# Two level products, the first branch product and the gated rows of a hybrid mixer, moved on the matmul queue

## The chip, the cores and the metric

The kernel runs on one core of a Trainium2 chip. The metric is the device time of one execution in microseconds (us). Matmuls run on TensorE (PE in the rows, its weight loads PEld), elementwise work on VectorE (DVE) and ScalarE (ACT), a few decay terms on GpSimd (POOL), and the weight loads are issued from the queue of SyncE (SP). The engines run side by side and meet at semaphores; each takes its own instructions in program order.

## The reference

The program is two transformer blocks in a row on 256 tokens of width 1024, two layers each, in float32. The part that the change touches is the mixer of the second block, which runs twice, once for each of its layers:

- `proj = h @ w_in` with 5632 columns, split into a linear-recurrence branch (HGRN2: queries, forget gates, values, output gate; 4 heads of 128), a stick-breaking attention branch (queries, keys, values; 8 heads of 64) and two gates of width 1024.
- HGRN2: `o_t = S_t^T q_t` with `S_t = diag(f_t) S_(t-1) + k_t v_t^T`; the result is root-mean-square normalised per head and multiplied with `silu` of its output gate.
- Stick-breaking: `o_t = sum over s<t of sigmoid(z_ts) prod(1 - sigmoid(z_tj)) v_s`.
- `y = sigmoid(ga) * (o_a @ w_branch_a) + sigmoid(gb) * (o_b @ w_branch_b)`, and the mixer gives `y @ w_out`.

After the first mixer comes a dense feed-forward layer, after the second a mixture of 8 experts, two per token.

## The kernel before

The 256 tokens are two tiles of 128 (`M = 2`). A float32 weight is split into a high part (rounded by ACT) and a low part (DVE's difference), and a product is three matmuls: high by high, high by low, low by high. The columns of `w_in` are cut into 22 halves of 256. Halves 0 to 7 give transposed outputs (`half_T`, banks by the ring `me.p`), halves 8 to 21 natural ones (`half_natural`, ring `me.a`, 24 matmuls for each of the two token tiles). For each half ACT rounds the weights to `wmh`, DVE makes the low part (L2534), and PE waits for both (`parts`).

PSUM has 8 banks. A `Ring` is a list of banks with two semaphores, one counted up by PE when a bank is filled, one by its reader when it is free again; `claim` takes the next bank and waits until its last reader is done. `drained(ring)` lets PE wait until everything filled in this ring has been read. `me.v` has banks 0, 1, 2; `me.v2`, which counts on the same semaphores, has 0 and 1 while bank 2 belongs to the attention outputs (`me.o`).

What PE does in a mixer, in the order of its queue, written out by hand:

1. Half 0, first 128 columns, one token tile after the other; then `roots()`, four small matmuls that spread the row norms into bank 5 (L1191), and the wait until DVE has copied them to `rrow` (L2565); then the rest of half 0 (L1179 to L1181) and halves 1 to 7.
2. The loop of 14 natural halves (L1242, index `i`). Behind some halves stand attention scores, the sums of kept logarithms (L1226 to L1229) and values (L1236, L1237), and, by `LEVEL_AT`, one level product of HGRN2 each (L1139, 16 small matmuls): the recurrence is done over block sizes 1, 2, 4 to 64 and 128, and for each DVE first gathers the product before (L2645), scales two factors (L2632, L2633) and reports `level_ready` (L2689). The product of block size 128 (L1131) is the last; DVE copies it to `sx` (L2639).
3. Three waits for the rings `me.v2`, `me.a` and `me.o` (L1264 to L1266), and then the stick-breaking branch product in four parts of 8 matmuls each (`branch_b`, L667): tokens 0, columns 0 to 511; then the two HGRN2 outputs (L1279, L1281); then the other three parts.
4. Eight transposes of the normalised, gated HGRN2 rows `oa` (L1291); ACT rounds them to `oah` (L1920), DVE makes `oal` (L2746), and the HGRN2 branch product (L1314 to L1316) waits for both.
5. `turn_sum` (L1302) transposes the sum of the branches, which DVE has gated and added (L2717, L2764), and the output projection follows.

DVE's order in steps 3 and 4 is: gate part (0, 0) of the stick-breaking product, copy the two HGRN2 outputs (L2724), normalise and gate them (L2728 to L2739, the last reports `oa_ready`), gate the other parts, then `oal`, then the low parts of the first two halves of `w_out`. The slot of the stick-breaking branch's weights is released when its last part is done, and SP then loads the second tile of `w_out` into it.

Of the kernel before, what the change touches and what calls it, by code (L numbers as in the profile page):

```python
# [23 lines left out]
P = 128  # L24
S = 256
M = S // P
D = 1024
# [44 lines left out]

LEVEL_AT = {1: 0, 3: 1, 4: 2, 6: 4, 7: 8, 9: 16, 10: 32, 12: 64, 13: 128}
HEAD_AT = {i + 4: i for i in range(SH)}

# [75 lines left out]
class Ring:  # L153
# [12 lines left out]
    def take(self, eng):  # L166

        self.n += 1
        eng.wait_ge(self.filled, self.n)
        return self.banks[(self.n - 1) % len(self.banks)]  # L170


def weight_plan():
# [54 lines left out]
def build(nc, A, out, dbg=None):  # L228
    plan, order = weight_plan()
    ctx = ExitStack()  # L230
    with ctx:
# [123 lines left out]
        with ExitStack() as st:  # L355
# [19 lines left out]
            sgb = sbuf("sgb", [P, M, D], stack=st)  # L375
            oa = sbuf("oa", [P, M, 512], stack=st)
            oah = sbuf("oah", [P, 4, S], F32R, stack=st)
            obT = sbuf("obT", [P, 4, S], stack=st)
# [27 lines left out]
        ps = ctx.enter_context(nc.psum_tensor("ps", [P, 8, 512], F32))  # L406
# [14 lines left out]
        v_filled, v_read = sem("v_filled"), sem("v_read")  # L421
# [91 lines left out]
        def tile_view(key, k, w, store=raw):  # L513
            return store[:, plan[key][0], 0:k * w].rearrange("p (k n) -> p k n", k=k)
# [42 lines left out]
        def arrived(eng, key):  # L557
            s, f = plan[key]
            eng.wait_ge(slot_full[s], 16 * (f + 1))
# [55 lines left out]
        def _(pe):  # L615
            me = Side(pe)
            mm, tr = nc.tensor.matmul, nc.tensor.transpose
# [12 lines left out]
            def drained(ring):  # L630

                pe.wait_ge(ring.read, ring.n)
# [17 lines left out]
            def released(key, ring):  # L650

                freed[key] = (ring.filled, ring.n)
# [9 lines left out]
            def product(ring, key, m, src, w=512, kc=KD, c0=0):  # L662

                wv = tile_view(key, kc, max(w, D) if kc == 4 else w)
                b = ring.claim(pe)
                for k in range(kc):
                    t = mm(ps[:, b, 0:w], src[:, k, m * P:(m + 1) * P], wv[:, k, c0:c0 + w], start=(k == 0), stop=(k == kc - 1))  # L667
                t.then_inc(ring.filled, 1)

            def natural(b, wh_, wl_, ks=range(KD), tokens=range(M)):  # L670


                for m in tokens:
                    for k in ks:
                        o, ms = ps[:, b, m * HW:(m + 1) * HW], slice(m * P, (m + 1) * P)
                        mm(o, uh[:, k, ms], wh_[:, k, :], start=(k == 0 and m == 0), stop=False)  # L676
                        mm(o, uh[:, k, ms], wl_[:, k, :], start=False, stop=False)  # L677
                        t = mm(o, ul[:, k, ms], wh_[:, k, :], start=False, stop=(k == KD - 1 and m == M - 1))  # L678
                return t
# [61 lines left out]
            for f in range(KD):  # L741
                me.see(xr_ready)
                b = me.a.claim(pe)
                for i in range(2):
                    t = mm(ps[:, b, i * S:(i + 1) * S], gw[:, i * KD + f, :], xr[:, f, :], start=True, stop=True)
# [5 lines left out]
            for c in range(4):  # L751
# [5 lines left out]
                b = me.y.claim(pe)  # L757
                for k in range(KD):
# [3 lines left out]
                    t = mm(o, lo[:, k, c * P:(c + 1) * P], xa[:, k, :], start=False, stop=(k == KD - 1))  # L762
# [189 lines left out]
            for j in range(4):  # L952
                b = me.v.claim(pe)
                for i in range(4):
                    t = tr(ps[:, b, i * R:(i + 1) * R], xc[0:R, (4 * j + i) * P:(4 * j + i + 1) * P], const[0:R, 0:R])
# [8 lines left out]
            b = me.a.claim(pe)  # L964
            for kv in range(2):
                arrived(pe, ("cmp", kv))
                w1 = tile_view(("cmp", kv), 16, CH)
                for l in range(16):
                    t = mm(ps[0:NG * NCMP, b, kv * CH:(kv + 1) * CH], xcT[:, kv, l, :], w1[:, l, :],
                           start=(l == 0), stop=(l == 15))  # L970
# [7 lines left out]
            b = me.a.claim(pe)  # L978
# [8 lines left out]
            b = me.v.claim(pe)  # L987
            for g in range(NG):
                for hc in range(2):
                    mm(ps[0:NCMP, b, g * HD:(g + 1) * HD], h1T[:, hc, g * NCMP:(g + 1) * NCMP], w2[:, 0, hc, :],  # L990
                       start=(hc == 0), stop=(hc == 1))
# [134 lines left out]
            def level_product(lv):  # L1126
                me.see(level_ready)
                if lv == 128:
                    b = me.v2.claim(pe)
                    for h in range(HH):  # L1130
                        t = mm(ps[:, b, h * P:(h + 1) * P], t2[:, h, 0:P], t2[:, h, P:S], start=True, stop=True)  # L1131
                    t.then_inc(v_filled, 1)
                    return
                ks, qs = (kk, qh) if lv == 0 else (t2, t2)
                for hp in range(2):
                    b = me.v2.claim(pe)
                    for a in range(2):
                        for m in range(M):
                            t = mm(ps[:, b, (a * M + m) * P:(a * M + m + 1) * P], ks[:, 2 * hp + a, m * P:(m + 1) * P],  # L1139
                                   qs[:, 2 * hp + a, m * P:(m + 1) * P], start=True, stop=True)  # L1140
                    t.then_inc(v_filled, 1)
# [9 lines left out]
            def mixer(layer):  # L1151
# [33 lines left out]
                def roots():  # L1185


                    me.see(diag_made)
                    b = me.r.claim(pe)
                    for m in range(M):  # L1190
                        t = mm(ps[:, b, m * P:(m + 1) * P], C("one"), rdiag[:, m, :], start=True, stop=True)  # L1191
                    t.then_inc(r_filled, 1)
                    drained(me.r)

                def half_natural(ring, q):

                    wh_, wl_ = parts(q)
                    natural(ring.claim(pe), wh_, wl_).then_inc(ring.filled, 1)
                    half_used[layer, q] = (ring.filled, ring.n)

                q = 0
# [37 lines left out]
                        t.then_inc(o_filled, 1)  # L1239


                for i in range(HALVES):  # L1242
                    j, c = divmod(i, 2)
                    half_natural(me.a, 8 + i)
                    if c == 1:
                        released(tiles[REST[j]], me.a)
                    h = HEAD_AT.get(i, SH if i > 11 else -1)
                    if i == min(HEAD_AT) - 1:
                        pe.wait_ge(before_ready, layer + 1)
                        sb_scores(0)  # L1250
                    if h >= 0 and i <= max(HEAD_AT) + 1:
                        if h + 1 < SH:
                            sb_scores(h + 1)
                        if h < SH:
                            if h:
                                sb_values(h - 1)
                            sb_keep(h)
                        elif h:
                            sb_values(h - 1)
                    if i in LEVEL_AT:  # L1260
                        if LEVEL_AT[i] == 0:
                            drained(me.p)
                        level_product(LEVEL_AT[i])
                drained(me.v2)  # L1264
                drained(me.a)
                drained(me.o)  # L1266
                me.v.n = me.v2.n
                arrived(pe, ("branch", layer, 1))

                def branch_b(m, half):  # L1270
                    product(me.v, ("branch", layer, 1), m, obT, w=512, kc=4, c0=half * 512)

                branch_b(0, 0)

                for m in range(M):
                    b = me.v.claim(pe)
# [5 lines left out]
                    t.then_inc(v_filled, 1)  # L1282
                branch_b(0, 1)
                branch_b(1, 0)
                branch_b(1, 1)
                released(("branch", layer, 1), me.v)
                me.see(oa_ready)
                for m in range(M):
                    b = me.q.claim(pe)
                    for k in range(4):  # L1290
                        t = tr(ps[:, b, k * P:(k + 1) * P], oa[:, m, k * P:(k + 1) * P], ident)  # L1291
                    t.then_inc(oa_turned, 1)

                def turn_sum(half):

# [737 lines left out]
        def _(dve):  # L2033
# [23 lines left out]
            def low_out(site, q):  # L2057

                me.see(mh_ready)
                v.tensor_tensor(out_view(site, q, raw_low), out_view(site, q), out_high(site, q)[:].bitcast(F32),  # L2060
                                ALU.subtract).then_inc(ml_ready, 1)
# [492 lines left out]
            def mixer(layer):  # L2554
# [152 lines left out]

                low_branch(0)
                collect(len(levels) - 1, 128)
                me.v.n = me.v2.n  # L2710
                low_branch(1)


                def gated_branch(dst, m, half):
                    cs = slice(half * 512, half * 512 + 512)
                    b = me.v.take(dve)
                    return v.tensor_tensor(dst[:, m, cs], ps[:, b, :], dst[:, m, cs], ALU.mult).then_inc(v_read, 1)  # L2717
# [20 lines left out]
                link(v.reciprocal(small[:, 32:40], small[:, 24:32]))  # L2738
                v.tensor_tensor(o8, o8, small[:, 32:40].unsqueeze(2).to_broadcast([P, 8, P]), ALU.mult).then_inc(oa_ready, 1)  # L2739
                gated_branch(sgb, 1, 0)  # L2740
                gated_branch(sgb, 1, 1)
                for m in range(M):
                    b = me.q.take(dve)
                    me.see(oah_ready)
                    ms = slice(m * P, (m + 1) * P)
                    v.tensor_tensor(oal[:, :, ms], ps[:, b, :].rearrange("p (k t) -> p k t", k=4), oah[:, :, ms].bitcast(F32),  # L2746
                                        ALU.subtract).then_inc(oal_ready, 1)
                low_out(2 + layer, 0)
                low_out(2 + layer, 1)

# [548 lines left out]
```

## Time and profile before

| | |
|---|---|
| time, median of 3 runs | 2362.54 us (2361.96 to 2364.03) |
| profiled execution | 2363.0 us, span 2361.4 us |
| busy PE / PEld / DVE / ACT / POOL | 98% / 82% / 72% / 58% / 4% of the span |
| chain that ended last | PE 94%, DVE 3%, ACT 1%, issue 1%, DMA 1% |
| granted TensorE clock, mean | 0.993 of full speed |
| first mixer, second mixer | about 685 to 905 us, about 1149 to 1375 us |
| expert stage | about 1376 to 2361 us |

A row of the timeline gives the start in us, the time from the first start to the last end in us, the engine, the line, what it writes and reads, and the count; in brackets stands how long the engine was idle before and what released it. Matmuls are pipelined: one starts before the one before it has ended, and the ends are modelled.

### The profile page before, as it was taken

The numbers are of one execution on the slowest core, as the hardware profiler recorded it, in microseconds if no ns is written. First come the engines' busy times: TensorE is split into PE (matmuls) and PEld (weight loads), VectorE is DVE, ScalarE is ACT, GpSimd is POOL, SyncE is SP. The second block draws the span as 40 slices with busy tenths as digits, with TensorE's granted clock in tenths as the row PEclk, the third lists the DMA queues.
The fourth block names the chain that finished last, engine by engine and source line by source line (L and its number), as shares of the span: only waits on it lengthen the run. The fifth ranks groups of instructions, "written<-read, shape, count | busy, mean of one in ns | idle before, by whom it ended". The sixth has DMA issues, their size and how long they took to land.

```text
span 2361.4 us, 31652 instructions
## 1 busy us (share of the span) xinstructions
PE 2308.6 (98%) x12274; PEld 1946.2 (82%) x12274; DVE 1698.5 (72%) x1612; ACT 1376.8 (58%) x1253; POOL 100.3 (4%) x111
## 2 busy tenths in 40 slices
PE   7999999999999999999999989999999999999998
PEld 6978857888889978888899788888888888888886
DVE  6655555655556776455666668888888898989897
ACT  4633314553446855433567457777777777777775
POOL 0000020000001100000011001000000000000020
PEclk9999999899999999999999999999999999999999
DMA  6555345155435336455243389999999999999992
GB/s 219 184 209 213 143 138 191 51 214 213 175 115 182 109 108 248 162 195 213 94 166 108 138 319 414 393 387 371 380 377 391 368 391 368 390 368 384 375 387 120
DMA packets 204633, 588.63 MB, mean 249 GB/s; under 512 B 9164, under 2 KB 17552, under 8 KB 204544
## 3 DMA queue, kind: packets, MB, share of 16 engines
q1 hardware_dynamic: 197696, 564.28, 64.3%
q0 software_dynamic: 6656, 23.04, 2.6%
q8 instruction: 64, 1.05, 0.2%
q14 instruction: 25, 0.20, 0.0%
q10 hardware_dynamic: 192, 0.05, 0.0%
HBM read 573.19 MB, written 14.16 MB: 249 GB/s over the span
## 4 chain that ended last, share of the span: by engine, by line
PE 94%; DVE 3%; ACT 1%; issue 1%; DMA 1%; ACTq 0%; DVEq 0%
PE ps L1406 9%; PE ps L1405 9%; PE ps L1407 9%; PE ps L782 8%; PE ps L784 8%; PE ps L783 8%; PE ps L1445 4%; PE ps L1444 4%; PE ps L1446 4%; PE ps L667 4%; PE ps L677 3%; PE ps L676 3%; PE ps L678 3%; PE ps L659 2%; PE ps L1179 1%; PE ps L1180 1%
## 5 line engine op out<-in xcount | busy, mean ns | idle before, releaser
L2072 DVE TENSOR_TENSOR more_low<-more_parts,high_parts 128x2048 fp32r<-128x2048 f32 x192 | 432.0, 2288 | 35.3 <-ACT high_parts L1514 34.3
L1514 ACT ACTIVATE high_parts<-more_parts 128x2048 fp32r<-128x2048 f32 x192 | 364.5, 1918 | 101.3 <-PE ps L1446 51.8
L1405 PE MATMUL ps<-high_parts,xmh 128*128 128x512 f32 x896 | 352.8, 394 | 2.4 <-issue 2.4
L1407 PE MATMUL ps<-high_parts,xml 128*128 128x512 f32 x896 | 349.4, 390 | 0.0
L2072 DVE TENSOR_TENSOR raw_low<-raw,high_parts 128x2048 fp32r<-128x2048 f32 x144 | 324.1, 2288 | 27.8 <-ACT high_parts L1514 27.8
L1514 ACT ACTIVATE high_parts<-raw 128x2048 fp32r<-128x2048 f32 x144 | 275.8, 1920 | 93.2 <-PE ps L1407 49.8
L1641 ACT ACTIVATE wh<-raw 128x4096 fp32r<-128x4096 f32 (+1 forms) x57 | 196.8, 3452 | 190.0 <-PE ps L784 176.8
L2250 DVE TENSOR_TENSOR wl<-raw,wh 128x4096 fp32r<-128x4096 f32 (+1 forms) x57 | 239.3, 4197 | 71.7 <-ACT wh L1641 71.7
L782 PE MATMUL ps<-wh,xh 128*128 128x512 f32 (+1 forms) x632 | 244.2, 386 | 3.1 <-issue 2.5
L784 PE MATMUL ps<-wh,xl 128*128 128x512 f32 (+1 forms) x632 | 239.9, 380 | 0.0
L783 PE MATMUL ps<-wl,xh 128*128 128x512 f32 (+1 forms) x632 | 239.7, 379 | 0.0
L1406 PE MATMUL ps<-more_low,xmh 128*128 128x512 f32 x576 | 224.5, 390 | 0.0
L1405 PEld LDWEIGHTS ps<-high_parts,xmh 128*128 128x128 f32 x896 | 168.3, 188 | 38.4 <-issue 2.6
L677 PE MATMUL ps<-raw_low,uh 128*128 128x256 f32 x704 | 198.1, 281 | 0.0
L1407 PEld LDWEIGHTS ps<-high_parts,xml 128*128 128x128 f32 x896 | 168.3, 188 | 36.0
L1444 PE MATMUL ps<-high_parts,hh 128*128 128x512 f32 x448 | 175.5, 392 | 2.9 <-DVE hl L2921 1.5
L1446 PE MATMUL ps<-high_parts,hl 128*128 128x512 f32 x448 | 174.4, 389 | 0.0
L782 PEld LDWEIGHTS ps<-wh,xh 128*128 128x128 f32 x632 | 119.1, 188 | 25.7 <-issue 3.3
L784 PEld LDWEIGHTS ps<-wh,xl 128*128 128x128 f32 x632 | 119.0, 188 | 23.0
L783 PEld LDWEIGHTS ps<-wl,xh 128*128 128x128 f32 x632 | 119.2, 189 | 21.0
L677 PEld LDWEIGHTS ps<-raw_low,uh 128*128 128x128 f32 x704 | 132.9, 189 | 0.1
L2534 DVE TENSOR_TENSOR raw_low<-raw,wmh 128x2048 fp32r<-128x2048 f32 x44 | 104.4, 2372 | 34.4 <-ACT wmh L1831 33.4
(555 smaller groups left out, 4464.7 us busy)
## 6 DMA issues: line engine op xcount, KB each, us to landing
more_parts<-in_moe_w_gate SPq DMA_DIRECT2D x78, 1024.0 KB, 5.3
more_parts<-in_moe_w_up SPq DMA_DIRECT2D x66, 1024.0 KB, 7.2
raw<-in_moe_w_down SPq DMA_DIRECT2D x64, 1024.0 KB, 6.3
more_parts<-in_moe_w_down SPq DMA_DIRECT2D x48, 1024.0 KB, 6.7
raw<-in_moe_w_up SPq DMA_DIRECT2D x46, 1024.0 KB, 5.3
raw<-in_w_in SPq DMA_DIRECT2D x22, 2048.0 KB, 8.1
raw<-in_f_w_in SPq DMA_DIRECT2D x20, 2048.0 KB, 8.5
raw<-in_moe_w_gate SPq DMA_DIRECT2D x34, 1024.0 KB, 6.7
```

The source lines that it names most:

```text
L677: mm(o, uh[:, k, ms], wl_[:, k, :], start=False, stop=False)
L782: mm(ps[:, bank, 0:n], xa, a, start=(begin and k == 0), stop=False)
L783: mm(ps[:, bank, 0:n], xa, l, start=False, stop=False)
L784: return mm(ps[:, bank, 0:n], xb, a, start=False, stop=(end and k == last))
L1405: mm(o, xmh[:, k, :], hi[:, cs], start=(k == 0), stop=False)
L1406: mm(o, xmh[:, k, :], lo[:, cs], start=False, stop=False)
L1407: t = mm(o, xml[:, k, :], hi[:, cs], start=False, stop=(k == KD - 1))
L1444: mm(o, ha[:, hs], hi[:, cs], start=(p == 0 and i == 0 and cc == 0), stop=False)
L1446: t = mm(o, hb_[:, hs], hi[:, cs], start=False, stop=(p == 3 and c == 3))
L1514: fn(part_high(j), part_raw(j), ACT.Copy).then_inc(hi_done, 1)
L2072: v.tensor_tensor(part_low(j), part_raw(j), part_high(j).bitcast(F32), ALU.subtract).then_inc(lo_done, 1)
L2250: v.tensor_tensor(wl[:, kind, 0:n], raw[:, plan[name][kind][0], 0:n], wh[:, kind, 0:n].bitcast(F32), ALU.subtract).then_inc(wl_full[kind], 1)
```

## The change

It has five parts, all in the mixer, and all but the number of waits leave the instructions as they are:

- The wait for the copy of the row norms (`drained(me.r)`) moves from `roots()` to the start of the loop of natural halves.
- The level products at `i` = 4 and `i` = 7 (`LEVEL_BETWEEN`) are no longer issued behind their half and its attention work, but within the next half, between its 24 matmuls for token tile 0 and its 24 for token tile 1.
- Of the three waits behind the loop only that for `me.o` stays ahead of the first part of the stick-breaking product. That part goes into bank 2 (`after_levels` puts bank 2 first in the ring and the two banks of `me.v2` behind it, on PE and on DVE), and the waits for `me.v2` and `me.a` follow it.
- The last part of the stick-breaking product is issued in two halves of 4 matmuls, with the wait for `oa_ready` and the eight transposes of the gated rows between them; the release of its weights moves behind the second half.
- On DVE `oal` now stands ahead of the gating of that last part.

```diff
+LEVEL_BETWEEN = (4, 7)
...
+def after_levels(v2):
+
+    banks = [0] * 3
+    banks[v2.n % 3], banks[(v2.n + 1) % 3], banks[(v2.n + 2) % 3] = 2, v2.banks[v2.n % 2], v2.banks[(v2.n - 1) % 2]
+    return banks
...
                     t.then_inc(r_filled, 1)
-                    drained(me.r)
-
-                def half_natural(ring, q):
+
+                def half_natural(ring, q, between=None):
 
                     wh_, wl_ = parts(q)
-                    natural(ring.claim(pe), wh_, wl_).then_inc(ring.filled, 1)
+                    b = ring.claim(pe)
+                    if between:
+                        natural(b, wh_, wl_, tokens=(0,))
+                        between()
+                        natural(b, wh_, wl_, tokens=(1,)).then_inc(ring.filled, 1)
+                    else:
+                        natural(b, wh_, wl_).then_inc(ring.filled, 1)
...
+                drained(me.r)
                 for i in range(HALVES):
                     j, c = divmod(i, 2)
-                    half_natural(me.a, 8 + i)
+                    half_natural(me.a, 8 + i, (lambda: level_product(LEVEL_AT[i - 1])) if i - 1 in LEVEL_BETWEEN else None)
...
-                    if i in LEVEL_AT:
+                    if i in LEVEL_AT and i not in LEVEL_BETWEEN:
...
+                drained(me.o)
+                me.v.n, me.v.banks = me.v2.n, after_levels(me.v2)
+                arrived(pe, ("branch", layer, 1))
...
+                branch_b(0, 0)
                 drained(me.v2)
                 drained(me.a)
-                drained(me.o)
-                me.v.n = me.v2.n
-                arrived(pe, ("branch", layer, 1))
...
                 branch_b(1, 0)
-                branch_b(1, 1)
-                released(("branch", layer, 1), me.v)
+                last_b = branch_b(1, 1, None, range(2))
                 me.see(oa_ready)
                 for m in range(M):
                     b = me.q.claim(pe)
                     for k in range(4):
                         t = tr(ps[:, b, k * P:(k + 1) * P], oa[:, m, k * P:(k + 1) * P], ident)
                     t.then_inc(oa_turned, 1)
+                branch_b(1, 1, last_b, range(2, 4))
+                released(("branch", layer, 1), me.v)
...
                 gated_branch(sgb, 1, 0)
-                gated_branch(sgb, 1, 1)
                 for m in range(M):
                     b = me.q.take(dve)
                     me.see(oah_ready)
                     ms = slice(m * P, (m + 1) * P)
                     v.tensor_tensor(oal[:, :, ms], ps[:, b, :].rearrange("p (k t) -> p k t", k=4), oah[:, :, ms].bitcast(F32),
                                         ALU.subtract).then_inc(oal_ready, 1)
+                gated_branch(sgb, 1, 1)
```

## Rows read from the trace of the kernel before

**Rows 1.** PE's waits in the first mixer: released by, us in total, times, longest.
```profile
PE ps L1139 <- DVEq L2689: 1.9, 2, 1.0
PE ps L1314 <- DVE oal L2746: 1.1, 1, 1.1
PE ps L667 <- DVE sx L2639: 0.8, 1, 0.8
PE ps L1179 <- DVE rrow L2565: 0.5, 1, 0.5
```

**Rows 2.** Timeline, PE and DVE, row norms and transposed halves of the first mixer.
```profile
692.13 0.66 PE L1191 MATMUL ps<-e,const 128*128 128x128 f32 x4
693.17 2.28 DVE L2534 TENSOR_TENSOR raw_low<-raw,wmh 128x2048 fp32r<-128x2048 f32 x1
693.31 0.39 PE L1179 MATMUL ps<-uh,wmh 128*128 128x256 f32 x1 [0.52 <-DVE rrow L2565]
696.25 0.28 PE L1179 MATMUL ps<-uh,wmh 128*128 128x256 f32 x1
722.23 2.28 DVE L2534 TENSOR_TENSOR raw_low<-raw,wmh 128x2048 fp32r<-128x2048 f32 x1
724.61 0.36 PE L1179 MATMUL ps<-uh,wmh 128*128 128x256 f32 x1
```

**Rows 3.** Timeline, PE and DVE, level products at i = 3 (end) and i = 4.
```profile
764.42 0.37 PE L676 MATMUL ps<-wmh,uh 128*128 128x256 f32 x1
771.74 0.27 PE L1229 MATMUL ps<-spl,signs 128*128 128x128 f32 x1
772.23 0.69 DVE L2633 TENSOR_TENSOR t<-qh,t 128x512 f32<-128x512 f32 x1
773.03 2.05 PE L1139 MATMUL ps<-t 128*128 128x128 f32 x16 [1.01 <-DVEq L2689]
```

**Rows 4.** Timeline, DVE and PE, level products at i = 6 and i = 7.
```profile
790.23 0.69 DVE L2633 TENSOR_TENSOR t<-qh,t 128x512 f32<-128x512 f32 x1
791.64 2.00 PE L1139 MATMUL ps<-t 128*128 128x128 f32 x16
801.81 2.00 PE L1139 MATMUL ps<-t 128*128 128x128 f32 x16
```

**Rows 5.** Timeline, PE, DVE and SP's queue, from the last level product to turn_sum.
```profile
853.69 1.05 PE L1131 MATMUL ps<-t 128*128 128x128 f32 x8
855.53 3.70 PE L667 MATMUL ps<-raw,obT 128*128 128x512 f32 x8 [0.78 <-DVE sx L2639]
859.78 0.69 DVE L2717 TENSOR_TENSOR sgb<-ps,sgb 128x512 f32<-128x512 f32 x1 [0.86 <-ACT sgb L1912]
861.75 10.46 PE L667 MATMUL ps<-raw,obT 128*128 128x512 f32 x24
861.95 0.69 DVE L2724 COPY oa<-ps 128x512 f32<-128x512 f32 x1 [0.87 <-PE ps L1281]
868.86 1.22 DVE L2739 TENSOR_TENSOR oa<-oa,small 128x1024 f32<-128x1024 f32 x1
872.05 1.04 PE L1291 MATMUL ps<-const,oa 128*128 128x128 f32 x8
872.24 0.37 SPq L3021 DMA_DIRECT2D raw<-in_w_out  x1
873.38 1.29 DVE L2746 TENSOR_TENSOR oal<-ps,oah 128x512 fp32r<-128x512 f32 x2 [0.44 <-ACT oah L1920]
874.22 0.47 PE L1314 MATMUL ps<-wmh,oah 128*128 128x512 f32 x1 [1.14 <-DVE oal L2746]
881.03 0.69 DVE L2764 TENSOR_TENSOR sga<-sga,sgb 128x512 f32<-128x512 f32 x1
882.61 1.04 PE L1302 MATMUL ps<-const,sga 128*128 128x128 f32 x8
```

**Rows 6.** Windows: stretch, length, busy PE, PEld, DVE, ACT, POOL, clock, DMA share, GB/s.
```profile
1400.00:2340.00 940.00, 938.54 (x4257) 775.36 (x4256) 828.51 (x498) 689.29 (x458) 28.29 (x23) 1.00 0.98 374
```

More of the change, by code:

```diff
@@ L1263, in mixer, with branch_b @@
                         level_product(LEVEL_AT[i])
+                drained(me.o)
+                me.v.n, me.v.banks = me.v2.n, after_levels(me.v2)
+                arrived(pe, ("branch", layer, 1))
+                def branch_b(m, half, bank=None, ks=range(4)):
+                    wv = tile_view(("branch", layer, 1), 4, D)
+                    b = me.v.claim(pe) if bank is None else bank
+                    for k in ks:
+                        t = mm(ps[:, b, :], obT[:, k, m * P:(m + 1) * P], wv[:, k, half * 512:half * 512 + 512],
+                               start=(k == 0), stop=(k == 3))
+                    if k == 3:
+                        t.then_inc(v_filled, 1)
+                    return b
+                branch_b(0, 0)
                 drained(me.v2)
                 drained(me.a)
-                drained(me.o)
-                me.v.n = me.v2.n
-                arrived(pe, ("branch", layer, 1))
-                def branch_b(m, half):
-                    product(me.v, ("branch", layer, 1), m, obT, w=512, kc=4, c0=half * 512)
-                branch_b(0, 0)
                 for m in range(M):
@@ L2709, in mixer @@
                 collect(len(levels) - 1, 128)
-                me.v.n = me.v2.n
+                me.v.n, me.v.banks = me.v2.n, after_levels(me.v2)
                 low_branch(1)
```

## The prediction

> **What bounds the kernel.** I read the page first: PE is busy 98% of the span, and the chain that ended last is PE for 94%. So time can go only where PE stands still, and PE's waits come next. In the first mixer there are five; the four that the change bears on sum to 4.3 us [rows 1], the second mixer has the same four with the same figures, and the rest of the program has none of these lines. Then the timeline around each wait, to see what the releaser itself waited for: an engine that follows PE moves along when PE gets earlier, and one that goes its own way takes the gain back.
>
> **How a wait is priced.** The idle figure in brackets counts from the modelled end of the matmul before. The path feels the distance between starts: L1229 starts at 771.74 and the level product at 773.03, 1.29 apart [rows 3], while without a wait matmuls here follow each other by 0.11 to 0.12 (24 of L1179 to L1181 take 2.94 with a restart in it [rows 2]). That wait costs 1.29 - 0.11 = 1.18, not 1.01. The Trainium skill (Perfetto Trace Analysis, Tensor Engine Instruction) says that the profiler computes a matmul's end from its size and does not observe it; the trace agrees, as the bracket and the starts differ. By the brackets the sum below would be 6.5 us; I go by starts.
>
> **Part 1, row norms.** Four L1191 start from 692.13, the last about 0.39 later (0.66 less its own 0.27), so the next matmul could start at 692.63. It starts at 693.31 [rows 2]: 0.68. What is late next is the low part of half 1: DVE's 693.17 + 2.28 = 695.45 [rows 2]. PE would reach half 1 at 692.63 + 2.94 = 695.57 instead of 696.25, just behind it. Value 0.68; bounds 0.5 (the bracket, or 0.1 to 0.2 of new wait for the low part) and 0.74. The wait moved ahead of the natural halves is long met there, seven halves later: nothing.
>
> **Part 2, level products.** At i = 4 PE now begins half 13 where it waited, and its weights are there: the low part was DVE's step before the gathering and the factors whose last one runs at 772.23 [rows 3]. Token tile 0 takes 24 matmuls, 2.8 us, so the product comes at about 774.7, well behind `level_ready` (772.92). Gain 1.18. The cost is one more switch from small matmuls to the half: the first matmul behind a level product takes 0.37 instead of 0.28 [rows 3], so 0.09 (bounds 0 and 0.2). The product's reader, DVE's gathering, comes only with the next level at i = 6, over 10 us later. Behind the product on PE stand 24 matmuls that end when they would have ended anyway. At i = 7 there is no wait to remove (L1139 at 801.81 has no bracket [rows 4]); only the switch stays, -0.09. The wait at i = 3, the other half of the 1.9 [rows 1], is not touched. Together 1.18 - 0.18 = 1.00, bounds 0.7 and 1.2.
>
> **Part 3, free bank.** L1131 starts at 853.69, eight in 1.05, the last 0.78 later. The branch product starts at 855.53 [rows 5]. Without the copy of `sx` in the way it starts about 0.12 behind the last, at 854.59: 0.94. It waits for `me.o` alone, and the copy that frees bank 2 stands a half earlier in DVE's order. The two waits behind it come 3.4 us later (8 matmuls at 0.43: 24 span 861.75 to 872.05 [rows 5]) and find the copy done. Bounds 0.78 and 1.0.
>
> **Part 4, gated rows.** Before: 8 matmuls of the last part (3.43), then from the first transpose to L1314 874.22 - 872.05 = 2.17 [rows 5], in which PE works 0.89. After: 4 matmuls (1.72), transposes 0.89, 4 matmuls (1.72): 4.33 instead of 5.60, gain 1.27, and the 2.61 from the first transpose to L1314 cover the 2.17 that ACT and DVE need for `oah` and `oal`, as DVE's gating of the last part now stands behind `oal`. The added risk is the wait for `oa_ready`, which now has four matmuls and all the rest queued behind it. It came at 868.86 + 1.22 = 870.08, for transposes at 872.05, a slack of 1.97. Now they come at 872.05 - 0.94 - 1.72 = 869.39. But DVE's chain moves too: its second copy at 861.95 waited for PE [rows 5], and PE is 0.94 earlier; it can start once the gating (859.78, held by ACT, not by PE) and the first copy are through, about 861.1. So `oa_ready` is 0.85 earlier, 869.23, and PE meets it with 0.16 to spare. If DVE did not move, PE would wait 0.69. Value 1.27; bounds 0.6 and 1.28.
>
> The DMA for `w_out` at 872.24 [rows 5] is issued when the last part is done, now at about 872.2, so it does not get earlier although PE does; what it fills is first used two halves into the output projection, behind `turn_sum` at 882.61 [rows 5] less 2.2. I count nothing. Next on DVE is `y_ready`: 881.03 + 0.69 = 881.72 for `turn_sum` at 882.61, a slack of 0.89. PE gets 0.94 + 1.27 = 2.21 earlier; DVE's block begins behind the gating of the last part, now at about 872.9 instead of `oal`'s end at 874.67, so 1.8 earlier. Slack 0.4: no wait.
>
> **Sum.** 0.68 + 1.00 + 0.94 + 1.27 = 3.89 for a mixer, 7.8 us for two. From the profiled execution, 2363.0 (span 2361.4 and 1.6 around it), that is 2355.2. That execution is 0.5 above the median of the runs, 2362.54; for the median I forecast **2354.7**. By the upper bounds (0.74 + 1.2 + 1.0 + 1.28 = 4.2, so 8.4) it is 2354.1, by the lower (0.5 + 0.7 + 0.78 + 0.6 = 2.6, so 5.2) 2357.4. About 0.2%, 4.7 us, is what a measurement of this kernel tells from no change.
>
> **Rivals.**
>
> *The chain of DVE does not follow.* Slack is thin in three places: half 6 starts at 724.61, 0.10 behind its low part (722.23 + 2.28 [rows 2]), so the 0.68 could go there; at i = 6 the factors end at 790.92 and the product starts at 791.64 [rows 4], 0.7 of slack, so some 0.4 of part 2 could; and `oa_ready` could take 0.7. Left: 3.89 - 1.8 = 2.1 per mixer, 4.2 us, 2358.3, which counts as no change. For it: DVE has long stretches without idle there. Against: these stretches begin with ACT's rounding of a half's weights, and that starts when PE frees the buffer.
>
> *Given back in the expert stage.* There DMA is busy for a share of 0.98, at 374 GB/s [rows 6]. If the weights set the pace, PE would wait for them and the whole 7.8 could go: 2362.5. Against it PE is busy 938.54 of 940 us, and the loads follow PE's releases, so they start earlier too. [...]
>
> *Slower.* The wait for `oa_ready`, moved ahead of half a part of the product. L1314 comes 2.61 behind the first transpose, so if `oa_ready` comes later than 874.22 - 2.61 = 871.61, 1.53 later than its 870.08 [rows 5], parts 3 and 4 together cost instead of gaining. The 1.68 of parts 1 and 2 would have to be eaten as well, and 2.35 (half of 4.7) more, so it decides from 1.53 + 1.68 + 2.35 = 5.6 us late. At 6 us late a mixer loses 6 - 3.21 = 2.8, two lose 5.6: 2368.1. DVE would have to be held by something that is not in its rows now.
>
> *It doesn't do what it says.* Interleaving could cost a restart of PE each time as long as the wait it removes (1.18): then part 2 is -1.2 and the rest 2.9, 1.7 per mixer, 3.4 us, 2359.1: no change.
>
> **How the numbers follow.** Forecast 0.70; DVE not following 0.14; given back 0.06; costly restarts 0.05; slower 0.05. The range takes the forecast's own bounds, 2354.1 to 2357.4, widened below by the 0.6 between median and fastest run, and above to the case in which DVE does not follow, with as much again: 2353.5 to 2358.9. Faster by over 0.2% (below 2357.8): 0.70 and a few hundredths of the second case, 0.74. Within: 0.20. Slower: 0.06.
>
> **What would show it.** PE's waits in a mixer lose L1179, L667 and L1314 altogether, and L1139 keeps one of 0.9. L676 follows L1229 by 0.1 at i = 4. L667 starts 0.9 behind the first L1131. L1314 starts without a bracket, 2.6 behind the first transpose; a bracket on L1291 with `oa` means that DVE did not follow. PE's busy time stays as it is. I am wrong if new waits on L2534's low parts, on L2764 or on `oa` appear with the size of the old ones, or if the expert stage gets longer.

## The result, and the profile after

The median is 2352.01 us over six runs, against 2362.25 over six runs of the kernel before, 10.2 less: ratio 0.9959, interval 0.9949 to 0.9969. The profiled execution took 2353.54 us (span 2351.9), 9.5 less than that of before. Faster was forecast, but 2352.01 lies 1.5 under the low end of the range.

PE's waits in the first mixer, the view of [rows 1], in the kernel after (released by, us in total, times, longest); from 688 us on this is the whole list, and the fifth wait that the prediction counts, 0.5 us ahead of the row norms (L892, now L900), stays as it was:

```profile
PE ps L1147 <- DVEq L2711: 0.9, 1, 0.9
```

L1147 is the L1139 of before. Of four lines one is left, at half its size: the wait at `i` = 3, which the change does not touch. Now the timeline of PE, DVE and SP's queue in the same mixer (start, duration, engine, line, what, count, bracketed idle):

```profile
690.28 0.66 PE L1199 MATMUL ps<-e,const 128*128 128x128 f32 x4
690.70 0.37 PE L1187 MATMUL ps<-uh,wmh 128*128 128x256 f32 x1
691.32 2.28 DVE L2556 TENSOR_TENSOR raw_low<-raw,wmh 128x2048 fp32r<-128x2048 f32 x1
693.75 0.36 PE L1187 MATMUL ps<-uh,wmh 128*128 128x256 f32 x1
...
719.83 2.28 DVE L2556 TENSOR_TENSOR raw_low<-raw,wmh 128x2048 fp32r<-128x2048 f32 x1
722.21 0.36 PE L1187 MATMUL ps<-uh,wmh 128*128 128x256 f32 x1
...
769.35 0.27 PE L1242 MATMUL ps<-spl,signs 128*128 128x128 f32 x1
769.46 0.34 PE L684 MATMUL ps<-wmh,uh 128*128 128x256 f32 x1
769.85 0.69 DVE L2655 TENSOR_TENSOR t<-qh,t 128x512 f32<-128x512 f32 x1
772.34 1.95 PE L1147 MATMUL ps<-t 128*128 128x128 f32 x16
774.05 0.37 PE L684 MATMUL ps<-wmh,uh 128*128 128x256 f32 x1
777.05 0.70 PE L1153 MATMUL ps<-sqT,skT 64*128 64x256 f32 x2
...
850.08 1.06 PE L1139 MATMUL ps<-t 128*128 128x128 f32 x8
850.97 3.60 PE L1286 MATMUL ps<-raw,obT 128*128 128x512 f32 x8
857.09 8.75 PE L1286 MATMUL ps<-raw,obT 128*128 128x512 f32 x20
864.28 1.22 DVE L2761 TENSOR_TENSOR oa<-oa,small 128x1024 f32<-128x1024 f32 x1
865.67 1.04 PE L1311 MATMUL ps<-const,oa 128*128 128x128 f32 x8
866.55 1.88 PE L1286 MATMUL ps<-raw,obT 128*128 128x512 f32 x4
867.86 0.79 PE L1336 MATMUL ps<-wmh,oah 128*128 128x512 f32 x1
868.46 0.37 SPq L3043 DMA_DIRECT2D raw<-in_w_out  x1
868.50 0.40 PE L1337 MATMUL ps<-raw_low,oah 128*128 128x512 f32 x1
875.52 0.69 DVE L2786 TENSOR_TENSOR sga<-sga,sgb 128x512 f32<-128x512 f32 x1
876.66 1.03 PE L1324 MATMUL ps<-const,sga 128*128 128x128 f32 x8
```

Read it against [rows 2, 3, 5], start to start. The row norms are followed by the half after 0.42 instead of 1.18. At `i` = 4 the half follows L1242 (L1229 of before) after 0.11, and the product, in its middle, has no bracket. The branch product starts 0.89 behind the last level product's first matmul, instead of 1.84. The transposes find `oa` ready since 864.28 + 1.22 = 865.50, and the HGRN2 branch (L1336, before L1314) starts without a bracket.

Five stretches of PE's queue that together hold all edits, start to start, in us per mixer:

| stretch | before | after | gain | forecast |
|---|---|---|---|---|
| row norms to the first level product (L1191 to L1139) | 55.17 | 54.6 | 0.57 | 0.68 |
| `i` = 4: L1229 to the scores of `i` = 5 (L1145) | 8.93 | 7.70 | 1.23 | 1.09 |
| `i` = 7: scores to scores of `i` = 8 | 10.17 | 10.18 | 0.0 | -0.09 |
| last level product to the transposes (L1131 to L1291) | 18.36 | 15.59 | 2.77 | 2.66 |
| transposes to `turn_sum` (L1291 to L1302) | 10.56 | 10.99 | -0.43 | -0.45 |
| sum | | | 4.1 | 3.89 |

So 8.3 us for two mixers against 7.8. The rows of this table repeat to 0.1 us in all five profiles of either kernel, but for the one fall of the clock below. The last two rows are parts 3 and 4: 0.94 + 1.72 up to the transposes, 1.27 - 1.72 behind them.

The expert stage, the view of [rows 6] (stretch, length, busy PE, PEld, DVE, ACT, POOL, clock, DMA share, GB/s), in the kernel after:

```profile
1400.00:2340.00 940.00, 937.03 (x4251) 773.17 (x4249) 828.92 (x501) 684.27 (x457) 28.91 (x24) 1.00 0.96 369
```

PE is busy 937.03 of 940 us, against 938.54 in [rows 6], and the DMA is no fuller: the stage gives nothing back.

### The profile page after: what moved, and what is told of

The parts are those of the page before. It is cut to its first block, busy times and chain, and to the rows that moved or that the text cites. A ratio compares the mean times of both kernels' runs of the same rounds, so it can differ in the third digit from the quotient of the medians.

```text
span 2351.9 us, 31651 instructions
## 1 busy us (share of the span) xinstructions
PE 2304.0 (98%) x12274; PEld 1941.1 (83%) x12274; DVE 1697.9 (72%) x1612; ACT 1377.3 (59%) x1253; POOL 100.4 (4%) x111
## 3 DMA queue, kind: packets, MB, share of 16 engines
q8 instruction: 64, 1.05, 0.2%
## 4 chain that ended last, share of the span: by engine, by line
PE 95%; DVE 3%; ACT 1%; DMA 1%; issue 1%; ACTq 0%; DVEq 0%
PE ps L1428 9%; PE ps L1427 9%; PE ps L1429 9%; PE ps L790 8%; PE ps L792 8%; PE ps L791 8%; PE ps L1467 4%; PE ps L1466 4%; PE ps L1468 4%; PE ps L685 3%; PE ps L684 3%; PE ps L686 3%; PE ps L675 3%; PE ps L667 2%; PE ps L1147 1%; PE ps L1188 1%
```

## The experiments

The theory at this point: the mixers give 8.3, each edit for itself, and what lies between 8.3 and 10.2 is not the change's. The rivals: the edits work on each other; or the rest is saved in stages that the diff does not touch; or it is falls of the clock behind a wait that is gone. The letters of the theories change in the expectations: up to `after_no_between`, A is falls of the clock, B is scatter between medians, and C is prices of the waits that are too small by a third.

**The two kernels again.** No edit; the scatter of one kernel is the yardstick.

> The kernel before, unchanged, against itself. The change gave 10.2 us between the medians of six runs where 7.8 was forecast; the two profiled executions differ by 9.5, of which 5.7 lie in the second mixer (from the last matmul of the row norms to the first transpose of the expert stage), 4.1 in the first. Theory A (the clock): in the second mixer of before, the granted clock was 0.58 from 1236 to 1240 us, right behind the wait of the level product at i = 4, and the 16 matmuls took 3.4 us instead of 1.8; such a fall comes in some executions and not in others. It expects that this second profile of the same kernel shows the falls at other places (none, or one in the first mixer, or also at i = 3), that a mixer without a fall is 1.8 us shorter than one with it, and that single runs scatter by some 2 to 5 us. Theory B (only scatter between medians): mixers as long as before, ratio 0.998 to 1.002, and the 2.4 us are inside what this run shows against itself. Theory C (my prices of the waits are too small by a third): mixers of before as long as in the first profile, in every profile, with or without a fall.

> The changed kernel again, timed on the chip of this call. Theory A: no fall of the clock inside a mixer, since the wait at i = 4 is gone, unless the wait at i = 3 sets one off; 3.9 to 4.1 us less in a mixer of before without a fall; median 8 to 10 us below before. Theory B: 7.8 us, ratio 0.9967. Theory C: 10 us, ratio 0.9958, with the surplus in both mixers alike.

Before: 2362.56 (2358.39 to 2364.16, 11 runs), ratio 1.0004 [0.9995, 1.0013]. After: 2349.77 (2347.8 to 2352.51, 5 runs), 0.9952 [0.9938, 0.9966]. Eleven executions of one kernel lie up to 5.8 us apart, more than the 2.4 us between 10.2 and 7.8. This C is out: the stretches give 8.3, so the prices were 0.5 short of it and not a third.

**The level products alone, and all but them.** The first is before with `LEVEL_BETWEEN`, the second is after with none:

```diff
-LEVEL_BETWEEN = (4, 7)
+LEVEL_BETWEEN = ()
```

> Only part 2 of the change: the level products at i = 4 and 7 between the token tiles, all else as before. By my price 1.0 us for a mixer, 2.0 in all, ratio 0.9991. Theory A: in the profile no wait and no fall of the clock at i = 4, and over the runs 2 to 4 us less than before. Theory C: 2.6 us and more in both mixers, without a fall in before.

> The changed kernel without part 2 (the level products at i = 4 and 7 behind their halves as before). By my price 5.8 us below before, ratio 0.9975, and 2.0 above the changed kernel. Theory A: the wait of 1.0 at i = 4 is back, in both mixers, and the granted clock can fall behind it, so the distance to the changed kernel is 2 to 5 us in single executions. Theory B: 2.0 us and no fall that matters. Theory C: the distance is 2.6 and the same in both mixers.

Alone 2359.69 (10 runs), 0.9987 [0.9978, 0.9997]; all but them 2354.25 (9 runs), 0.9974 [0.9965, 0.9984]. PE's waits in the first mixer, level products alone:

```profile
PE ps L1321 <- DVE oal L2753: 1.1, 1, 1.1
PE ps L1140 <- DVEq L2696: 0.9, 1, 0.9
PE ps L668 <- DVE sx L2646: 0.8, 1, 0.8
PE ps L1180 <- DVE rrow L2572: 0.5, 1, 0.5
```

The wait of 1.0 at `i` = 4 is gone and the others are those of [rows 1]. The stretch of `i` = 4 takes 7.70 here and 8.94 in the other kernel, the rest of the table as in before and in after: the parts add up and do not touch one another.

**One part each.** Only the row norms' wait moved (`drained(me.r)` to the loop); only the bank and the order of the three waits; only the transposes inside the last part, with `oal` ahead.

> Only part 1: the wait for the copy of the row norms moved to the natural halves. One look; what counts is the length of a mixer in the profile, against 463.9 us (first matmul of the row norms in mixer 0 to the last in mixer 1) and 218.5 us (from there to the first transpose of the expert stage) of before without a fall of the clock. My price 0.68 for a mixer; if my prices are too small by the same share everywhere, 0.75. If DVE does not follow, 0 to 0.3, as half 6 then waits for its low part.

> Only part 3: the first part of the stick-breaking product into the free bank 2. My price 0.94 for a mixer, if the gated rows follow by as much; if ACT and not PE sets them, the wait in front of the HGRN2 branch product grows by what is gained and the mixer gains 0.1 to 0.3 only.

> Only part 4: the transposes of the gated rows inside the last part of the stick-breaking product. My price 1.27 for a mixer. A bracket on the transposes (waiting for the gated rows) would take up to 0.7 of it.

One run each (2358.41, 2359.84, 2356.70 against 2361.2 of before) says little; the stretches say it. Row norms: 54.6 instead of 55.17, 0.57. Bank: L1131 to `turn_sum` 27.94 instead of 28.92, 0.98 (1.05 up to the transposes, 0.08 paid back behind them). Transposes: 27.54, 1.38. In the kernel with only the bank the wait behind the transposes keeps its size, and in the one with only the transposes the wait for `sx` does. First mixer, only the bank:

```profile
PE ps L1328 <- DVE oal L2760: 1.1, 1, 1.1
```

and only the transposes:

```profile
PE ps L1274 <- DVE sx L2647: 0.8, 1, 0.8
```

**Other level products.** `LEVEL_BETWEEN = (4,)` instead of `(4, 7)`, and `(3, 4)`, which takes the wait that is left:

> The kernel after, but the level product of i = 7 stands behind its half again (LEVEL_BETWEEN = (4,)). Prediction's step: it costs 0.09 us per mixer to have it between the token tiles, so this kernel would be 0.2 us faster than after. By the profiles so far the two places take 10.18 and 10.17 us between the scores around them: no difference, i = 7 plays no part in the gain. Rival: the product of i = 7 gives DVE a later start and something behind it is late (i = 9's product would then wait in after and not here): a bracket on L1139 at i = 9 in one of them. Theory A for the whole: mixers 459.8 and 214.2, outside 1676 to 1680.

> The changed kernel, but with the level products at i = 3 and 4 between the token tiles instead of 4 and 7: it takes away the other wait of the level products too (0.9, counted by starts 1.0), and the switch at i = 7. By my price 0.9 to 1.0 for a mixer, about 2.0 us below the changed kernel, if what DVE reports for i = 4 still comes before the first 24 matmuls of the next half end; if DVE's step for i = 4 is what stands behind both waits, the wait comes back at i = 4 and nothing is gained. If falls of the clock behind these waits make up what was gained beyond 7.8 us, no profile of this kernel shows one inside a mixer, and its median lies 2 to 3 us below the changed kernel.

With 4 alone: 2351.61 (5 runs), 0.9967 [0.9953, 0.9981], and the mixers as long as with 4 and 7 (674.0 both): `i` = 7 gives and costs nothing. With 3 and 4 (2.0 us below after were expected): 2349.02 (2348.83 to 2354.25, 5 runs), 0.9958 [0.9943, 0.9972]. PE has no wait left in the first mixer; the product of `i` = 3 starts without a bracket, as that of `i` = 4 does:

```profile
761.36 1.95 PE L1147 MATMUL ps<-t 128*128 128x128 f32 x16
770.54 1.95 PE L1147 MATMUL ps<-t 128*128 128x128 f32 x16
```

From the first level product to L1242 of `i` = 4 it takes 23.30 instead of 24.44: 1.14 per mixer, 2.3 in all. This is the shortest of the kernels by its profile; the intervals of the times overlap with those of after, so the 2.3 us are shown by the stretches alone.

**Where the other 2 us went.** More executions of both kernels, each with a profile and most with many runs. From here on theory A says that the change gives 8.3 in the mixers and the rest is which executions were caught; B, that some 2 us are saved outside of them; C, that falls of the clock behind the removed wait are the rest. I split each span in two: from the first row-norm matmul (L1191) of the first mixer to the router's first transpose (L1336 of before, L1358 of after), which holds both mixers and the dense layer between them, and everything outside of that, where the code is the same.

> The kernel before, unchanged, for a third profiled execution. Question: in which stage do the executions of one kernel differ, and does the 2 us between the mixers' 8.3 and the 10.2 of the medians belong to the change? Theory A (the change gives 8.3 in the mixers and nothing elsewhere; the rest is the granted clock, which falls for a varying time in stages the change does not touch): the first mixer and what follows up to the second's row norms again 464.0 us, the second mixer 218.5, or 220.2 if the clock falls behind a wait again; everything outside of these two 1676 to 1680, the same band as the kernel after. Theory B (the stages outside get shorter with the change by some 2 us): outside of the mixers 1679 or more here, and 1677 or less in the kernel after.

> The kernel before once more, a fourth profiled execution. Theory A: mixers 464.0 and 218.5 (220.2 with a fall of the clock behind the wait at i = 4), outside of them 1676 to 1680 with no order between the kernels. Theory B: outside of the mixers 1679 or more.

> The kernel after, unchanged, for a third profiled execution. Theory A: first mixer 459.8, second 214.2, outside of them 1676 to 1680 as in the kernel before, the half-clock stretches in the attention and at the router's entry of varying length. Theory B: outside of the mixers 1677 or less.

> The kernel after, unchanged, timed more often beside the kernel before. Open: all profiled executions of both kernels put 8.3 us into the mixers, while the mean of 16 runs of after lies 10.1 us under the mean of 78 runs of before, with an interval of about 8.9 to 11.3. Theory A (8.3 is all, the rest is which executions were caught): the difference of the means shrinks towards 8.3 with more runs, and outside of the mixers the profile shows 1674 to 1680. Theory B (some 2 us are saved in the untouched stages, because the clock falls there less often): the difference stays at 10, and outside of the mixers the mean over the profiles of after is 2 us under that of before (1677.2 over four).

> The kernel after once more. Theory A: mixers 674.0 us, outside of them 1674 to 1680; difference of the means towards 8.3. Theory B: mixers 674.0, outside 1674 to 1677; difference 10.

> The kernel before once more. Theory A: mixers 682.3 us (683.9 with a fall of the clock behind the wait at i = 4), outside 1674 to 1680. Theory B: mixers 682.3, outside 1677 to 1680. Theory C (what is missing are falls of the clock behind the wait at i = 4, which the changed kernel does not have): a mixer length of 684 again, so that more than one mixer in ten shows the fall.

| profiled executions | span | the mixers' part | outside |
|---|---|---|---|
| before, five | 2361.4, 2362.5, 2356.3, 2359.3, 2357.8 | 683.9, 682.5, 682.3, 682.3, 682.3 | 1677.5, 1680.0, 1674.0, 1677.0, 1675.5 |
| after, five | 2351.9, 2350.5, 2348.0, 2351.9, 2352.5 | 674.1, 674.0, 674.0, 674.0, 674.0 | 1677.8, 1676.5, 1674.0, 1677.9, 1678.5 |

But for the 683.9 the mixers' part repeats to 0.2 us, and it differs by 8.3. Outside, one execution of each kernel falls short of the 1676 to 1680 that I had expected, and the means are 1676.8 and 1676.9: no difference, but with a scatter of 6 us between executions of one kernel five of each leave some 3 us open either way. So B finds no support here, and is not excluded. The pair with the highest granted clock, 0.996, differs by the mixers alone, 8.3; the pair at 0.995 differs by 7.4. Before (`look_before_2`), and after (`look_after_2`):

```profile
core 0: 2356.3 us, clock 0.996
```

```profile
core 0: 2348.0 us, clock 0.996
```

The timed runs alone do not settle it. The latest 14 of after average 2353.1 and the 31 of before beside them 2361.3, 8.2 apart; the 16 earlier ones of after lay 9.7 to 11.2 below their neighbours. Over all, 30 runs of after have the median 2352.68 and 109 of before 2361.18, 8.5 apart; the means are 9.2 apart, with an interval of about 8.1 to 10.2. So 8.3 is in every interval, but near the low end of the last one, and up to 1.9 us saved outside of the mixers stay possible. Two numbers on record speak for A. Among the 132 runs that can be compared at the same granted clock, 0.993 to 0.996, the kernels are 8.5 apart on average, though 5.9 to 10.4 by the value of the clock. And by the clock records of the ten traces PE ran at half clock outside of the mixers for 22.5 us on average in either kernel, the program's last fall left out. The runs of after had a mean granted clock of 0.9945 against 0.9942; whether that is chance is not shown.

One thing that varies outside is the granted clock. Windows around the attention of the first block, which the diff does not touch (columns as in [rows 6]). First profile of before:

```profile
426.00:440.00 14.00, 13.70 (x78) 12.21 (x78) 9.56 (x28) 8.15 (x19) 0.00 (x0) 0.63 0.00 1
460.00:470.00 10.00, 8.11 (x48) 7.74 (x48) 3.16 (x15) 1.05 (x4) 0.00 (x0) 0.66 0.00 0
```

Before (`look_before_2`):

```profile
426.00:440.00 14.00, 13.01 (x112) 11.48 (x111) 11.14 (x35) 8.76 (x23) 0.00 (x0) 1.00 0.01 1
460.00:470.00 10.00, 9.83 (x58) 9.87 (x59) 2.01 (x8) 1.07 (x2) 0.00 (x0) 0.66 0.01 2
```

The same code had the clock at 0.63 in one execution and at 1.00 in the other, with 78 and 112 matmuls done in the same 14 us (the second execution is 1.1 us ahead there). PE's waits there are short (for the whole program the list has L1074 with 2.1 us in three, L1060 with 1.7 in three); what makes the clock fall in one execution and not in the next, these rows do not show. The figure of a window is a mean over the full and the half level. The Trainium skill (TensorE: Matmul & The Clock Gate, Part 1: The HAM clock gate) names the two levels, 2.4 and 1.2 GHz; the trace agrees, as the window from 1237 to 1240 us below, inside a fall, has 0.50.

Another part of the scatter lies ahead of all of these falls. The first matmul of L1060 (L1068 of after), in the same attention, starts between 398.6 and 401.6 us in the ten executions, while the window from 21 to 415 us has a granted clock of 1.00 in each. The earliest, in after (`same_after`), and the latest, in before (`look_before_3`); the columns are the duration in ns (shortest, median, longest), then the first and the last start in us:

```profile
L1068 PE MATMUL ps<-const,pr x96: 271/273/421, 398.6 to 455.6; 128*128 128x128 f32 x96
```

```profile
L1060 PE MATMUL ps<-const,pr x96: 270/273/421, 401.6 to 460.0; 128*128 128x128 f32 x96
```

What sets these 3 us I did not find out.

Theory C, falls behind the removed wait, has one case. Timeline of the first profile of before, second mixer, the product of `i` = 4; the window around it and one inside it; and the same product in the run that repeated before:

```profile
1236.53 3.68 PE L1139 MATMUL ps<-t 128*128 128x128 f32 x16 [1.02 <-DVEq L2689]
```

```profile
1236.00:1240.00 4.00, 3.47 (x17) 3.47 (x17) 3.82 (x4) 3.92 (x6) 3.44 (x2) 0.58 0.00 0
1237.00:1240.00 3.00, 3.00 (x17) 3.00 (x15) 2.96 (x3) 2.95 (x4) 3.00 (x2) 0.50 0.00 0
```

```profile
1236.95 2.05 PE L1139 MATMUL ps<-t 128*128 128x128 f32 x16 [1.02 <-DVEq L2689]
```

After the same wait of 1.02 the sixteen matmuls took 3.68 once and 2.05 otherwise: 1.6 us lost, the 683.9 of the table. It is one of ten mixers in the five profiles of before; the four other kernels that keep the wait have eight more mixers and no such fall. One in 18 is some 0.2 us per execution. The 16 mixers with the wait moved show none, which can be chance, so a gain from this is not shown, and it would be too rare to carry 1.9.

## Why the prediction was wrong in size and right in direction

Of the 2.7 us between 2354.7 and 2352.01, 0.5 lies in the terms (8.3 against 7.8), 1.4 in the base (the median of three runs, 2362.54, against 2361.18 of 109), 0.7 in the six runs of after (2352.01 against 2352.68 of thirty); the 0.2 left over is the distance of all medians, 8.5, from 8.3.

**The step that failed** is the first term of the sum, its base, with the scatter laid around it: 2362.54, the median of three runs, stood for the kernel's time, and the 0.6 from it to the fastest of the three for what executions vary by. The 109 runs of before have the median 2361.18 and go from 2357.31 to 2364.85 (after: 2347.59 to 2359.65). With this base the forecast's own 7.8 gives 2353.4, already under the low end of the range, while the measured 8.3 from the old base gives 2354.2, inside it. The three runs lay on the long side; a granted clock of 0.993 stood in the table, and I did not ask whether it differs from one execution to the next. I had also passed over the row at 1236.53: the second mixer was said to have the same four waits with the same figures, and its product takes 3.68 where [rows 3] has 2.05.

A second term was put at nothing without a reason: the restart of PE behind a wait, which together with the place of a product is worth some 0.1 us in each of parts 2 to 4. Together with the switches, which cost less than priced, it turns 7.8 into 8.3. The sum's upper bound, 8.4, held; those of part 2 (1.2, measured 1.23) and part 4 (1.28, measured 1.38) did not. That the sum came so near is partly luck, as part 1 was too large by 0.11 and the other three too small.

**Part 1, 0.57 instead of 0.68.** PE did leave the row norms 0.76 earlier, above my bound. Half 1 then waits for its low part: 691.32 + 2.28 = 693.60, start at 693.75, 3.05 behind L1187 instead of 2.94, so 0.11 back, as the bound of 0.1 to 0.2 had it. The other 0.08 is a restart: the second matmul of half 1 follows the first by 0.20 now and by 0.12 before. After, and before:

```profile
693.95 0.28 PE L1188 MATMUL ps<-ul,wmh 128*128 128x256 f32 x1
```

```profile
696.37 0.28 PE L1180 MATMUL ps<-ul,wmh 128*128 128x256 f32 x1
```

Half 6, the place that the first rival named, took at most 0.02: it starts 31.93 behind the row norms now and 32.48 before, 0.55 earlier, and in both kernels 0.10 behind its low part (719.83 + 2.28 = 722.11 for 722.21). So DVE did follow.

**Part 2, 1.23 instead of 1.00.** I left out the restart: behind the wait the sixteen matmuls take 2.05 [rows 3], in the middle of the half 1.95, so the move gives the distance between starts and 0.10 more. Only half of that is the wait, as products that follow L1229 without one take 2.00 [rows 4]; the other half is the place. And the switches hardly cost: 1.18 + 0.10 - 1.23 = 0.05 at `i` = 4 instead of 0.09, and nothing at `i` = 7, where the place gives back what the switch takes. The rival of costly restarts is out.

**Part 3 alone 0.98 instead of 0.94, part 4 alone 1.38 instead of 1.27.** The same 0.10 stands in part 3: from the first matmul of the branch product to the second batch is 6.12 now and 6.22 in [rows 5], where the product followed a wait; 0.95 by the starts and 0.10 make the 1.05 up to the transposes. Behind the transposes part 4 alone pays 0.35 instead of 0.45, as the HGRN2 product restarts no more, and with part 3 0.43. My marker, L1314 2.6 us behind the first transpose, missed: L1336 stands 2.19 behind it. Only its second matmul (868.50, 2.83 behind, against 2.48 before) shows the four matmuls in between, as L1336's record begins while they still run.

**The slacks held.** `oa_ready` comes at 865.50 for transposes at 865.67: 0.17, forecast 0.16; the slower rival needed it 5.6 us late. `y_ready` is at 875.52 + 0.69 = 876.21 for `turn_sum` at 876.66: 0.45, forecast 0.4. The DMA for `w_out` goes out 18.38 behind the last level product instead of 18.55: it did not follow PE's 2.8, and nothing waits for it. From the router's first transpose to the end it takes 985.4 to 987.7 us in the five profiles of before and 985.2 to 987.7 in those of after, so the second rival is out.

**Brackets or starts.** By the brackets the sum was 6.5, by the starts 7.8, and it is 8.3. The Trainium skill (Perfetto Trace Analysis, Tensor Engine Instruction) says that the end of a matmul is computed and not observed; the measured stretches are in line with that, as each wait was worth more than its bracket (0.52 against 0.57, 1.01 against 1.23, 0.78 against 0.98, 1.14 against 1.38).

## What to carry to other kernels

Price a wait of PE from start to start and add the restart, here 0.05 to 0.10 us; here that would have put parts 2 to 4 within 0.1 us of what they gave, and part 1 too high by its own new wait and restart. Moving a product into the middle of a half cost 0.05 us or less. Before setting a range, ask how far one kernel's executions lie apart: three runs did not tell it here, and a granted clock below 1.00 in untouched stages is a reason to ask. And split the span into the part that the diff touches and the rest: the one repeats to 0.2 us, the other scattered by 6.

## What the runs showed of the hardware

Executions of one kernel lie up to 7.5 us apart here (2357.31 to 2364.85 in 109 runs of before). Part of that goes with falls of the granted clock to half, whose place changes from one execution to the next: 0.63 or 1.00 in the same 14 us of attention. Another 3 us were there before the first of these falls (398.6 to 401.6 us at the same matmul). A wait of 1.02 us in an otherwise busy stage was followed by half clock in one of 18 mixers (16 matmuls in 3.68 us), and by full clock in the others (2.05); what decides it is open. Behind a wait sixteen small matmuls took 2.05 us, without one in the same place 2.00, and in the middle of a stream of others 1.95.
